# Landing order of an expert's last four w2 pieces, and the order in which a narrow expert multiplies them

## What was changed

The last four pieces of an expert land as (6,4), (6,5), (5,4), (5,5) instead of (5,4), (5,5), (6,4), (6,5). A narrow expert multiplies them in the new order; a wide one keeps its own order of use (`USE`, which also numbers its high parts). Slots follow the landing order. A slot given up with `y_ready`, at an expert's last down product, is now that of (5,5) as well as (6,5). The line at 2311 is in `big`.

```diff
--- before.py
+++ after.py
@@ -94,8 +94,11 @@
 GATE_UP = [(b, i) for b in range(NB) for i in range(4)]
 ORDER = sum([GATE_UP[4 * b:4 * b + 4] + [(b - 1, 4), (b - 1, 5)] * (b > 0) for b in range(NB)], [])
 ORDER += [(NB - 1, 4), (NB - 1, 5)]
-PLACE = {piece: n for n, piece in enumerate(ORDER)}
+USE = {piece: n for n, piece in enumerate(ORDER)}
 PER = len(ORDER)
+
+LANDING = ORDER[:-4] + ORDER[-2:] + ORDER[-4:-2]
+PLACE = {piece: n for n, piece in enumerate(LANDING)}
 HIGHS = 3
 
 STEPS = 2 * NB
@@ -572,11 +575,11 @@
         free_count = [0] * ESLOTS
         freed_by = {}
         for e_ in range(NE):
-            for b_, i_ in ORDER:
+            for b_, i_ in LANDING:
                 s_ = piece(e_, b_, i_)[0]
                 if i_ == 3:
                     freed_by[e_, b_, i_] = (gu_ready, e_ * STEPS + 2 * b_ + 2)
-                elif i_ == 5 and b_ == NB - 1:
+                elif i_ == 5 and b_ >= NB - 2:
                     freed_by[e_, b_, i_] = (y_ready, STEPS * (e_ + 1))
                 else:
                     free_count[s_] += 1
@@ -588,7 +591,7 @@
                 ins.then_inc(piece_free[piece(e, b, i)[0]], 1)
 
         def wait_free(eng, at_):
-            eng.wait_ge(*freed_by[(at_ // PER, *ORDER[at_ % PER])])
+            eng.wait_ge(*freed_by[(at_ // PER, *LANDING[at_ % PER])])
 
         def rows(w, a, n):
             return w[:, a:a + n].rearrange("(k p) n -> p k n", p=P)
@@ -629,7 +632,7 @@
                     sp.dma_start(d3[:, 0:nk], src).then_inc(full, 16)
 
             for e in range(NE):
-                for b, i in ORDER:
+                for b, i in LANDING:
                     s, turn_ = piece(e, b, i)
                     if turn_ == 0 and s < 2 * SLOTS:
                         sp.wait_ge(tile_ready, chunk_last[last_chunk[s // 2]] + 1)
@@ -1163,7 +1166,7 @@
                                 ins = pe.matmul(ps[0][H * half:H * half + H, :],
                                                 eh[:, b % 2, ((j % 2) * 2 + j // 2) * H:][:, 0:H],
                                                 piece_words(e, b, 4 + i)[:, o:o + BLK],
-                                                start=(b == 0 and j == 0), stop=(b == NB - 1 and j == 3),
+                                                start=(b == 0 and j == 0), stop=(b == NB - 2 and j == 3),
                                                 skip_group_check=True)
                         frees(ins, e, b, 4 + i)
                     return ins
@@ -1182,8 +1185,8 @@
                         down(b - 1)
                 next_gather(e)
                 turn(NB - 1)
-                down(NB - 2)
-                down(NB - 1).then_inc(y_ready, STEPS)
+                down(NB - 1)
+                down(NB - 2).then_inc(y_ready, STEPS)
                 if e + 1 < NE:
                     turn_weights(e + 1)
 
@@ -1196,7 +1199,7 @@
 
                 def piece_product(b, i, outs, high, low, first, last, parts=(range(4),)):
 
-                    n = e * PER + PLACE[b, i]
+                    n = e * PER + USE[b, i]
                     w_high_ = highs[n % HIGHS]
                     w_low_ = piece_words(e, b, i, ring_r)
                     for part_ in parts:
@@ -2308,7 +2311,7 @@
                             else:
                                 ins = dve.tensor_tensor(y, y, ps[half][:], ALU.add)
                         ins.then_inc(y_vector, 1)
-                    if b < NB - 1:
+                    if b < NB - 2:
                         dve.sem_inc(piece_free[piece(e, b, 5)[0]], 1)
                     if b == 1 and e + 1 < NE:
                         select(e + 1)
```

## What the kernel has to compute

```python
D_MODEL, SEQ, N_EXPERTS, TOP_K, D_FF_EXPERT = 1024, 256, 8, 2, 3584

def swiglu(h, w1, w3, w2):
    return (jax.nn.silu(h @ w1) * (h @ w3)) @ w2

def moe_swiglu(h, w_r, w1e, w3e, w2e):
    logits = (h @ w_r).astype(jnp.float32)
    vals, idx = lax.top_k(logits, TOP_K)
    wts = jax.nn.softmax(vals, axis=-1)
    comb = jnp.sum(jax.nn.one_hot(idx, N_EXPERTS, dtype=jnp.float32) * wts[..., None], axis=-2).astype(h.dtype)
    out = jnp.zeros_like(h)
    for e in range(N_EXPERTS):
        out = out + comb[..., e:e + 1] * swiglu(h, w1e[e], w3e[e], w2e[e])
    return out
```

## Where the time went without the edit

| | |
|---|---|
| time, median of 3 | 1845.16 us (1844.68 to 1845.89) |
| profiled execution | 1844.86 us, span 1843.1 us |
| PE busy | 1674.2 us (91%) |
| DVE, ACT busy | 936.2 us (51%), 531.9 us (29%) |
| DMA moved | 476.44 MB, 336 expert pieces of 1024 KB |
| a piece from issue to landing, median | 14.1 us |
| waits of PE L1137 for expert pieces | 68.5 us |

### Its profile

One profiled execution on the slowest core, in us unless ns is written; L12 is line 12 of the kernel. 1 busy time (PEld: TensorE's weight loads), 2 busy tenths in 40 slices (PEclk: granted clock), 3 DMA queues, 4 the chain that ended last, 5 costly groups with the idle time before them and its releaser, 6 DMA issues. The chain is left out here.

```text
span 1843.1 us, 20564 instructions
## 1 busy us (share of the span) xinstructions
PE 1674.2 (91%) x8374; PEld 1138.5 (62%) x8374; DVE 936.2 (51%) x1292; ACT 531.9 (29%) x674; POOL 5.0 (0%) x14
## 2 busy tenths in 40 slices
PE   6999989999999999989999899988879989787876
PEld 3788666888888766977887687323238863232322
DVE  5678656444447665983787787202027851100102
ACT  5321335100000126233676576000016730000001
POOL 0000000000000000000000000000000000000000
PEclk9999999999999999999899999999889999999999
DMA  9320955222221353274899699799999979999996
GB/s 361 108 92 2 384 201 190 92 91 92 92 80 61 111 186 137 92 267 151 313 373 357 236 374 350 287 394 393 393 393 394 393 278 388 394 394 393 392 394 267
DMA packets 224119, 476.44 MB, mean 259 GB/s; under 512 B 10002, under 2 KB 33012, under 8 KB 223988
## 3 DMA queue, kind: packets, MB, share of 16 engines
q1 hardware_dynamic: 222176, 474.24, 70.2%
q10 hardware_dynamic: 1812, 0.41, 0.1%
HBM read 473.58 MB, written 1.05 MB: 258 GB/s over the span
## 5 line engine op out<-in xcount | busy, mean ns | idle before, releaser
L1137 PE MATMUL ps<-ring,work 128*64 128x512 f32 x1120 | 274.9, 639 | 68.5 <-DMA ring<-in_e_w 68.5
L2225 DVE TENSOR_TENSOR mixT<-work,ps 64x256 f32<-64x256 f32 x70 | 29.7, 424 | 433.1 <-ACT work L1620 432.0
L1137 PEld LDWEIGHTS ps<-ring,work 128*64 128x64 f32 x1120 | 87.4, 146 | 229.6 <-issue 229.2
L1744 DVE TENSOR_TENSOR ring_rounded<-ring,hT_rounded 128x2048 fp32r<-128x2048 f32 x84 | 191.6, 2288 | 28.4 <-ACT hT_rounded L1637 21.4
L771 PE MATMUL ps<-ring_rounded 128*128 128x512 f32 (+1 forms) x472 | 171.9, 364 | 1.4 <-DVE ring_rounded L1744 1.1
L1637 ACT CAST hT_rounded<-ring 128x2048 fp32r<-128x2048 f32 x84 | 159.8, 1910 | 42.0 <-issue 24.0
L773 PE MATMUL ps<-ring_rounded 128*128 128x512 f32 (+1 forms) x408 | 145.2, 356 | 0.0
L773 PE MATMUL ps<-mixT_rounded,ring_rounded 128*128 128x512 f32 x328 | 127.6, 389 | 0.0
L1163 PE MATMUL ps<-ring,mixT 128*64 128x512 f32 x560 | 125.7, 593 | 0.0
L771 PE MATMUL ps<-mixT_rounded,work_rounded 128*128 128x512 f32 x304 | 118.3, 389 | 0.0
L772 PE MATMUL ps<-hT_rounded,work_rounded 128*128 128x512 f32 x304 | 118.3, 389 | 0.0
(11 more groups left out here) (269 smaller groups left out, 2675.6 us busy)
## 6 DMA issues: line engine op xcount, KB each, us to landing
ring<-in_e_w SPq DMA_DIRECT2D x336, 1024.0 KB, 14.1
ring<-in_w_mod SPq DMA_DIRECT2D x24, 2048.0 KB, 11.1
ring<-in_w_in SPq DMA_DIRECT2D x12, 2048.0 KB, 8.7
ring<-in_w SPq DMA_DIRECT2D x22, 1024.0 KB, 7.9
ring<-in_w_out SPq DMA_DIRECT2D x4, 2048.0 KB, 15.4
ring<-in_w SPq DMA_DIRECT2D x4, 2048.0 KB, 7.9
ring<-in_w SPq DMA_DIRECT2D x2, 1536.0 KB, 9.7
mixT<-in_ctx SPq DMA_DIRECT2D x2, 512.0 KB, 4.2
```

The costliest lines, as they stand in the source:

```text
L1137: ins = pe.matmul(acc[H * w:H * w + H, :], x[:, k, 0:H], piece_words(e, b, 2 * half + w)[:, kk * BLK:(kk + 1) * BLK], start=(k == 0), stop ...
L1744: return dve.tensor_tensor(dst, src, high, ALU.subtract)
L2225: dve.tensor_tensor(hid[H * q:H * q + H, b % 2, 0:256], esg[H:2 * H, b % 2, cols], ps[2 + b % 2][H:2 * H, cols], ALU.mult).then_inc(hid_re ...
```

## Measured

Run time went up by 0.6%.

The change makes the kernel slower: 1855.48 us median (1854.52 to 1857.72, 6 runs) against 1844.86 us (1843.43 to 1845.89, 6 runs) of the kernel before, a ratio of 1.006 with a 95% interval of 1.0047 to 1.0073. That is 10.6 us where 1.2 were forecast. The traces are of one execution each, of 1844.86 us before and 1855.43 us after.

The account below looks back on a forecast made before the run. The prediction took the experts at the kernel's end to be bound by transfers. It added two 0.58 us waits for ScalarE's copy to 1845.16 us and nothing for later refills: 1846.3 us, range 1844.6 to 1848.6.

Parts of the forecast that it names:

- Step 1: Narrow experts' ends: block 6's down matmuls wait for ScalarE's copy, 0.58 us later, twice on the path.
- later releases between narrow experts: Between narrow experts: the refill is issued at 1724.7, 7 us behind the last down matmul, so later release costs nothing.
- Step 2: Behind a wide expert: two refills wait until 1503.6 and 1506.3; transfers end near 1516.5, within DMA's standstill from 1511 to 1519.
- Step 3: Behind a wide expert: the later refills' loss fits DMA's gap, so the sum has no term for it.
- The rival that was priced at 1850.5 us: Both wide-to-narrow changes: held refills overrun the gap by 2 us each, or PE's first multiplies wait; slower given 0.11.

## Afterwards

### Why the prediction was wrong

**The cause.** Putting the last block's w2 pieces first makes a wide expert, which still multiplies them last, give up two slots late. Four refills, 4 MB, then start within 4 us, three of them at its very last down product. TensorE is through with the expert 5 us later and goes on to code that comes by DMA too, in the midst of those weights. TensorE idles 3.98, 4.58 and 4.49 us at the three boundaries behind wide experts instead of 2.00, 2.11 and 1.99: 6.95 of the 10.6 us lost. Shown three ways: with the new landing order in the wide experts alone the kernel took 1855.73 us against 1844.41; with the old order and the refills merely held until the last down product, 1857.42 us; and with the whole change but the refills held until TensorE was in the next expert, the gaps were 1.35, 1.36 and 1.59 us. That last kernel still took 1854.44 us, as its weights now came late: TensorE waited 3.46 and 3.45 us for a piece in the narrow experts behind the held refills. In all of these traces TensorE started 1.4 to 1.6 us behind the end of a packet of one instruction queue at these boundaries. With four refills started close together that packet ended 2.4 to 3.2 us behind TensorE's last work; with the refills held until behind the gather it ended within 0.1 us of it. The Trainium skill, "Runtime: NRT & Kernel Launch", section "Instruction fetch mechanics", says: "Branching breaks sequential prefetch.", and that code comes in blocks of 16 KiB. The traces agree for this queue: 87 packets and 1.43 MB both before and after, 16.4 KB each. A second instruction queue (44 packets, 0.36 MB before) moved 8.2 KB a packet. That the branch calls for the packet is drawn from the Trainium skill; the traces show when the packet came.

**Step 1, the narrow experts' down products now wait for ScalarE's copy, 0.58 us: right. That this counts twice on the path is not shown.** After, the last narrow expert shows it (timeline):

```profile
1832.88 0.44 PE L1154 MATMUL ps<-ident,mixT 128*128 128x128 f32 x2 [1.68 <-DVE mixT L2228]
1833.41 0.37 ACT L1625 COPY mixT<-ps 128x256 f32<-128x256 f32 x1 [1.49 <-PE ps L1154]
...
1833.84 7.09 PE L1166 MATMUL ps<-ring,mixT 128*64 128x512 f32 x32 [0.52 <-ACT mixT L1625]
```

0.52 us at each of the five narrow ends. With the narrow experts alone changed the kernel took 1846.06 us, 1.65 us more than before. The interval of the ratio, 0.9992 to 1.0017, holds the 1.2 us of the forecast and also no loss at all. The claim that later releases between narrow experts cost nothing holds within that interval too.

**Step 2, the refills behind a wide expert start up to 7 us later, and DMA is done with them before the next one is released: right, with the landing 1.3 us later than said.** Two pieces were said to start with the third and with the last down product, and the four to have landed 10.2 us behind that last start. They started at 1510.1 and 1512.8, to a tenth the times that were said, once the trace's own shift of 6.5 us is taken off. The last of the four landed at 1524.35, 11.5 us behind the last start. Then DMA stood almost still again until the next refill started at 1529.48. Two windows of the kernel after show it (DMA share and GB/s at the end):

```profile
1517.73:1522.22 4.49, 0.01 (x1) 0.00 (x0) 0.98 (x2) 0.00 (x0) 0.00 (x0) 1.00 1.05 395
...
1526.22:1529.22 3.00, 3.00 (x16) 0.98 (x14) 0.00 (x0) 0.09 (x1) 0.00 (x0) 1.00 0.02 5
```

**Step 3, therefore the later refills behind a wide expert cost nothing: this is the step that failed.** The sum had no term for them; 6.95 us of longer gaps stood in its place. It weighed the transfers against the next transfers alone. The standstill of DMA from 1511 to 1519 in the kernel before was not free: inside it lay TensorE's branch, whose 2 us gap was short only because code met queues that were running dry. Moving weights into the standstill, 1.77 MB of them within the 4.49 us gap alone, kept DMA on schedule and made TensorE late. The rival that was priced at 1850.5 us (refills overrunning the standstill, or first multiplies waiting for them) had the place right and the mechanism wrong: the first multiplies followed the gather without a wait. It also counted only the two changes from a wide to a narrow expert, at 2 us each (1850.3 by its own terms), while the boundary between the two first, wide experts lost 1.98 us as well.

**What else went into the 10.6 us.** Behind the longer gap at the third boundary TensorE also runs at the lower level of its clock, 1.2 instead of 2.4 GHz, for a while. Windows of 4 us from its restart at the third boundary, before and then after (the granted clock stands ahead of the DMA share; 1.00 is 2.4 GHz):

```profile
1513.27:1517.27 4.00, 4.00 (x26) 2.63 (x28) 0.00 (x0) 0.59 (x1) 0.00 (x0) 1.00 0.02 6
```

```profile
1522.22:1526.22 4.00, 4.00 (x18) 3.46 (x20) 0.00 (x0) 0.50 (x1) 0.00 (x0) 0.57 0.09 31
```

18 matmuls instead of 26. From the restart to the first expert multiply it took 3.40 us (1522.22 to 1525.62) instead of 1.98 (1513.27 to 1515.25), 1.4 us more. Together with the 2.50 us of gap, that boundary cost 3.9 us.

The third boundary is the clearest one. Over the 20 us from TensorE's restart, read the same way at all three boundaries, the mean granted clock was:

| kernel | gaps at the three boundaries, us | granted clock behind them |
|---|---|---|
| refills held until behind the gather | 1.35, 1.36, 1.59 | 1.00, 1.00, 1.00 |
| only narrow experts changed | 1.86, 1.92, 1.84 | 0.91, 1.00, 1.00 |
| before | 2.00, 2.11, 1.99 | 0.83, 0.91, 1.00 |
| after | 3.98, 4.58, 4.49 | 0.78, 0.92, 0.91 |
| before, refills held and started at once | 4.16, 3.92, 3.98 | 0.70, 0.91, 0.87 |
| only wide experts changed | 4.58, 4.56, 4.54 | 0.71, 0.88, 0.88 |

Taken together the clock is lower where the gaps are longer. A single boundary need not show it: at the second one it is 0.91 before and 0.92 after.

How the 10.6 us divide beyond the gaps was not isolated, as the half-speed stretches also move between executions. Of the 10.5 us between the traces before and after, 3.5 had arisen in the first expert's first block (907.27 against 903.82 us), before the change could act. Its multiplies ran at 0.63 us each there for a while instead of 0.39. The kernel with only the narrow experts changed is 3.4 us late there too, and its execution ended 2.9 us above before. Behind the first block the traces before and after thus drift apart by 7 us, the sum of the longer gaps, with losses and gains that cancel (TensorE waited 6.9 us less for pieces). A second reading sets the trace of the whole change against the kernel with only the narrow experts changed, whose trace is level with it at the end of the first wide expert (1024.95 and 1024.93 us). At TensorE's restart behind the third wide expert the difference is 7.8 us, and the longer gaps are 7.4 us of it. From there on it moves between 7.6 and 9.9 us, and the executions end 7.6 us apart.

### What to carry to other kernels

Where engines branch, code is one more transfer. Before moving loads to a time at which DMA stands still, look at what the other queues and the engines' branches do then. A gap that the profile puts down to "issue" at the first instruction behind a branch may be a fetch of code: look for a packet of an instruction queue that ends shortly ahead of the restart, and for what is queued around it. Ask also which slots a new landing order leaves to the last product: here two slots given up late turned spaced refills into a bunch at the branch. Swapping the order in the narrow experts alone kept the gaps at 1.84 to 1.92 us.

### What the runs showed of the hardware

TensorE's idle time behind a branch depended on the load of the DMA queues. Behind wide experts the gaps were 1.35 to 1.59 us with the refills held back, 1.84 to 2.11 us with the old order, where the queues ran dry about then, and 3.92 to 4.58 us with four refills started within 4 us. Behind narrow experts, where the queues were full, they were 4.67 to 4.78 us in all six kernels. From the code packet's end to the first matmul it was 1.4 to 1.6 us each time behind a wide expert, however full the queues. An idle stretch of TensorE of 4.49 us was followed by a granted clock of 0.57 in the next 4 us; behind one of 1.99 us it stayed 1.00 at the same place. Behind the other two gaps of the kernel before, of 2.00 and 2.11 us, it fell to 0.83 and 0.91 in the mean of the next 20 us.
